# Spreading an expert's rows over all 52 slots of the gather and the scatter, instead of the lowest ones

## The chip, the cores and the metric

The kernel runs on one core of one Trainium2 chip. The metric is the device time of one execution in microseconds (us), the median of several runs. The core has five compute and issue engines (TensorE or PE, VectorE or DVE, ScalarE or ACT, GpSimd or POOL, SyncE or SP) and 16 DMA engines, which carry the transfers of every queue.

## What is computed

One layer of a streaming encoder for 384 tokens (256 prompt frames and 8 x 16 sample frames; 16 meta tokens run through the mixers only), all in float32. Cut to its parts:

```python
u = rmsnorm(h, norm1); p = u @ w_in                  # 2048 -> 8192
# mixer A: gated short convolution; mixer B: S5 state scan; both projected and gated
h = h + merged @ w_o
h = h + hier_moe(rmsnorm(h, norm2), ...)             # the part that the change touches
# hier_moe: the best of 4 groups, then the best 2 of its 8 experts; 32 experts in all
hg, hu = t @ w_gate[e], t @ w_up[e]                  # 2048 -> 256 each
out   += (silu(hg) * hu * gate) @ w_down[e]          # 256 -> 2048
y = rmsnorm(h, final_norm)
```

With 384 tokens and two experts for each there are 768 rows for 32 experts, 24 on average. The router run on the reference's inputs gives between 17 and 29 rows for an expert, and 42 and 32 for the experts 24 and 25. Sixteen experts have 17 to 24 rows, the other sixteen have 25 or more.

## The kernel before

**Stages.** The projections and the mixers come first; then `w_o` with the residual; then the router, in one go for all tokens (about 988 to 1009 us of the span); then the 32 experts one after another (to about 1590 us); then the sum of the two expert outputs of each token, the final norm and the output.

**Slots.** Each expert has C = 52 slots, which are the partitions 0 to 51 of the tile `xg`. The router counts, for each expert, the rank of a token among the tokens that chose it (L1748, L1749: ranks in `r(12, 14)`), and builds a one-hot matrix `oc` with `iota_c == rank` (L1750). `iota_c` is a row of 52 numbers, the same on all partitions, made by one POOL instruction (L1942); its entry p is the rank that goes to slot p, here p itself. A PE product of `oc` with the token numbers (L1161) gives `slots[p, e]`: which token sits in slot p of expert e, and which row of `ybuf` it goes to. A second product (L1223) places the scales of the rows in the same way. A slot without a token gets an index out of bounds (L1760). So an expert with n rows has them in the slots 0 to n-1.

**Per expert.** SP loads the weights (6 loads of 1 MB: `load_g` at L513 to L517 for `w_gate` and `w_up`, two halves each, `load_d` at L519 to L521 for `w_down`), each into one of six buffers. POOL gathers the rows: `gather_e` (L1964) copies the indices and issues one indirect DMA of 52 rows of 8 KB from `vbuf` to `xg` (L1953); indices out of bounds move no row. PE transposes the slots (L1176), ACT and DVE split them and the weights into a high and a low part (L800, L1766), PE multiplies (L1187), the scales and the gating follow, PE multiplies by `w_down` (L1207), ACT copies the result to `yo` (L819), and POOL scatters 52 rows of 8 KB to `ybuf` with one indirect DMA (L1959), again without the rows that are out of bounds. All compute works on 52 or 64 rows, whichever of them are filled.

**Order.** SP issues in program order, and each load waits for its buffer: a gate or up buffer is free when DVE has made its low part (semaphore `mlo`, L517), a down buffer when PE has multiplied by it (L521). In the loop SP issues the first two gate and up buffers of expert e+1, the two down buffers of e-1, then the last two gate and up buffers of e+1. The up half in the last of these, `mraw_b<-w_up`, is split by ACT and DVE and then used by PE; when DVE is done, the same buffer is loaded again. POOL issues the gather of e+1 and then the scatter of e-2.

**What the change touches.** The constant `C` (L39); the POOL block's `iota_c` (L1942) and the wait behind it (L1944); and the semaphore `cst`, which counts POOL's constants: PE waits for it at L1145 and DVE at L1717. The fourth and last step of that semaphore is `lst` (L1945).

```python
pool.iota(iota_c[:, :], pattern=[[1, C]], base=0, channel_multiplier=0, ...)        # L1942
TT(oc[t]..., iota_c[t, :]..., flat(r(12, 14))..., ALU.is_equal).then_inc(oc_done, 1)  # L1750, L1751
pool.indirect_dma_start(out=xg[0:C, :], in_=vbuf[:, :],
                        in_offset=bass.IndirectOffsetOnAxis(ap=idg[0:C, 0:1], axis=0), ...)   # L1953
```

Of the kernel before, what the change touches and what calls it, by code (L numbers as in the profile page):

```python
# [35 lines left out]
UK = 8  # L36
RAW, SPL = 2, 2
MRAW = 6
C = 52  # L39
CM = 68  # L40
EPS = 1e-6
TWO_PI_HI = 6.28125
# [6 lines left out]
def build(nc, ins, outs):  # L49
# [23 lines left out]
    Q = TN // TQ  # L73
    MORE = -(-TN // C)
    NITEM = MORE * NE
# [7 lines left out]
    with ctx:  # L83
# [3 lines left out]
        def sem(name):  # L87
            return ctx.enter_context(nc.semaphore(name))

        def dram(name, shape, dt=F32):  # L90
            return nc.dram_tensor(name, shape, dt, kind="Internal").ap()
# [3 lines left out]
        ybuf = dram("ybuf", (2 * TN, D))  # L95
        tab = dram("tab", (C * NITEM, 4), U32)

# [17 lines left out]
        base = (nc.sbuf_base + 31) // 32 * 32  # L115
        end = nc.sbuf_usable_end

        def at(name, off, shape, dt=F32):
            n = 4
            for s in shape[1:]:  # L120
                n *= s
            assert base + off + n <= end, (name, base + off + n, end)
            return nc.alloc_sbuf_tensor_at(name, shape, dt, offset=base + off)
# [89 lines left out]
        XL = 64  # L213
        assert C <= XL
        xT = at("xT", a_k + 1152, [P, KD, P], F32R)
        a_r = a_w
        sg = at("sg", a_r, [P, DE])
        act_ = at("act_", a_r + 1024, [P, DE])
        aT = at("aT", a_r + 2048, [P, 2, CM])
        gu = at("gu", a_r + 3648, [P, 2 * DE])  # L220
# [31 lines left out]
        iota_e = rt("iota_e", 10240, [P, NE])  # L252
        iota_c = rt("iota_c", 10560, [P, C])
        oc = rt("oc", 10784, [P, 2, Q, C])
        etog = rt("etog", 12512, [P, 2, Q, NE, 2])
# [5 lines left out]
        odn = at("odn", 2 * KD * DE * 4, [P, 2, D])  # L261
        oxT = at("oxT", a_m, [P, KD, C])
        oaT = at("oaT", a_m + KD * C * 4, [P, 2, C])
# [62 lines left out]
        cst = sem("cst")  # L326
# [5 lines left out]
        sc_out = sem("sc_out")  # L332
        m_in = [sem(f"m_in{s}") for s in range(MRAW)]
        mhi, mlo = sem("mhi"), sem("mlo")
# [19 lines left out]
        def ge(eng, s, v):  # L354

            if not (isinstance(v, int) and v <= 0):
                eng.wait_ge(s, v)
# [68 lines left out]
        XT += [(P, x_prompt[0][i * P:(i + 1) * P, :], L + i * P) for i in range(x_prompt.shape[1] // P)]  # L426
        XT += [(NB * L, x_sample.rearrange("b j d -> (b j) d"), NPC * L)]
        XR = [(src, c0) for _, src, c0 in XT[1:]]
        assert len(XT) == QX and NB * L == P and x_prompt.shape[1] % P == 0
        assert [c0 for _, c0 in XR] == [L + q * TQ for q in range(Q)]  # L430

        w_in_v = w_in[0].rearrange("(k p) n -> p k n", p=P)
# [24 lines left out]
        def _(sp):  # L457
# [10 lines left out]
            for g in range(NH2):  # L468
                load(n_xs + 2 * g, w_in_v, 0, g + XS)
                if g == 0:  # L470
                    for i, (n, src, _) in enumerate(XT):
                        sp.dma_start(xt[0:n, i, :], src).then_inc(x_in[i], 16)
                load(n_xs + 2 * g + 1, w_in_v, UK, g + XS)
                if g == 0:
                    for c, src in enumerate((b_re, b_im)):
                        sp.dma_start(bnat[:, c], src[0].rearrange("(s g) p h -> (g p) s h", g=2)).then_inc(b_in, 16)
                    for c, src in enumerate((state_re, state_im)):
                        sp.dma_start(srow[:, c], src[0].rearrange("b (s g) p -> (b s) (g p)", g=2)
                                      .rearrange("(m r) x -> r m x", m=2)).then_inc(s_in, 16)
                if g == 1:  # L480
                    for c, src in enumerate((c_re, c_im)):
                        for d in range(2):
                            sp.dma_start(crow[:, c, :, d * NP_:(d + 1) * NP_],
                                          src[0].rearrange("(m g) h p -> (g h) m p", g=P // NH)).then_inc(c_in, 16)
# [98 lines left out]
        def _(act):  # L583
# [226 lines left out]
            def ah(e):  # L810
                act.wait_ge(a_tr, e + 1)
                ge(act, dn_done, e)
                act.activation(aT[:, :, 0:C], PS[:, 1, 0:2 * CM].rearrange("p (k c) -> p k c", k=2)[:, :, 0:C],  # L813
                               ACT.Copy).then_inc(ah_done, 1)
# [63 lines left out]
            with act.If(over > 0):  # L878
                act.nop().then_inc(o_ye, 1)
                with act.Fori(0, (MORE - 1) * NE) as n:  # L880
                    act.wait_ge(o_tr, n + 1)
                    for b in range(4):
                        ins = act.activation(oxT[:, 4 * b:4 * b + 4, :],
                                             PS[:, 2 + b, 0:4 * CM].rearrange("p (k c) -> p k c", k=4)[:, :, 0:C],
                                             ACT.Copy)
# [3 lines left out]
                    act.wait_ge(o_at, n + 1)  # L889
                    act.activation(oaT[:, :, :], PS[:, 1, 0:2 * CM].rearrange("p (k c) -> p k c", k=2)[:, :, 0:C],  # L890
                                   ACT.Copy).then_inc(o_ac, 1)
# [22 lines left out]
        def _(pe):  # L914
# [139 lines left out]
            for g in range(ND2):  # L1054
                n = n_ga + 3 * g
# [23 lines left out]
            with pe.Fori(0, ND2 // 2) as i:  # L1079
                for h in range(2):  # L1080
                    n, g = n_gb + 6 * i + 3 * h, 2 * i + h
# [60 lines left out]
                logits(4 * NOB - 4 + f)  # L1142


            pe.wait_ge(cst, 4)  # L1145
            pe.wait_ge(es_done, 1)

            pe.matmul(PS[0:TQ, 7, 0:NE], lst[0:TQ, 0:TQ], esum[0:TQ, 0, :], start=True, stop=True,
# [19 lines left out]
            def xt_(e):  # L1168
# [3 lines left out]
                for b in range(2):  # L1172
                    for k in range(UK):
                        n = XS_ if k else CM
                        c = (UK * b + k) * P
# [17 lines left out]
            def at_(e):  # L1193
                pe.wait_ge(am_done, e + 1)
                ge(pe, ah_done, e)
                for k in range(2):
                    ins = pe.transpose(PS[:, 1, k * CM:(k + 1) * CM], act_[0:CM, k * P:(k + 1) * P],
                                       ident[0:CM, 0:CM])
# [88 lines left out]
        def _(dve):  # L1287
# [276 lines left out]
            for i in range(NH2):  # L1564
                n = n_cv + 4 * i
# [23 lines left out]
            for g in range(NH2):  # L1589
                n = n_xb + 2 * g  # L1590
# [28 lines left out]
            for g in range(ND2):  # L1619
                n = n_ga + 3 * g  # L1620
# [93 lines left out]
            bc = lambda ap, n: ap.unsqueeze(2).to_broadcast([TQ, Q, n])  # L1714
            flat = lambda ap: ap.rearrange("p a q -> p (a q)")
            iot = lambda n: iota_e[t, 0:n].unsqueeze(1).to_broadcast([TQ, Q, n])
            dve.wait_ge(cst, 4)  # L1717
            dve.wait_ge(htr, 4 * NOB)
            R(dve.tensor_copy(lg[t], PS[t, 3, 0:Q * NR].rearrange("p (q n) -> p q n", q=Q)))

# [160 lines left out]
        def _(pool):  # L1881
# [3 lines left out]
                               pattern=[[-1, P]], channel_multiplier=1).then_inc(idn, 1)  # L1885
# [43 lines left out]
            for q, (src, _) in enumerate(XR):  # L1929
# [4 lines left out]
                      allow_small_or_imprecise_dtypes=True).then_inc(tk_done, 1)  # L1934
# [4 lines left out]
            pool.memset(one[:, :], 1.0).then_inc(cst, 1)  # L1939
            pool.iota(iota_e[:, :], pattern=[[1, NE]], base=0, channel_multiplier=0,  # L1940
                      allow_small_or_imprecise_dtypes=True).then_inc(cst, 1)
            pool.iota(iota_c[:, :], pattern=[[1, C]], base=0, channel_multiplier=0,  # L1942
                      allow_small_or_imprecise_dtypes=True).then_inc(cst, 1)
            pool.wait_ge(cst, 3)  # L1944
            pool.affine_select(out=lst[:, :], in_=one[:, :], compare_op=ALU.is_gt, fill=0.0, base=0,  # L1945
                               pattern=[[1, P]], channel_multiplier=-1).then_inc(cst, 1)
            pool.wait_ge(htr, 4 * NOB)
# [93 lines left out]
```

## Time and profile before

| what | value |
|---|---|
| time, median of 3 runs | 1630.37 us (1630.3, 1630.37, 1633.0) |
| time of the profiled execution | 1634.83 us |
| its span, first to last instruction | 1632.9 us |
| PE busy | 1495.2 us (92%) |
| DVE busy | 940.5 us (58%) |
| ACT busy | 681.9 us (42%) |
| POOL busy | 419.3 us (26%) |
| moved by DMA | 343.50 MB, mean 210 GB/s |

The span is one execution seen by the hardware profiler. A busy share is an average over stages with different limits, so it doesn't say which engine sets the end: for that one reads the chain of waits that ended last, and the waits of one stage. Queue q1 carries what SP issues (the weights), q10 what ACT issues, q0 what POOL issues (the gathers and scatters among it).

### The profile page before, as it was taken

How to read it: one execution, taken by the hardware profiler on the slowest of the kernel's cores; microseconds unless marked ns; L12 is line 12 of the kernel's file. 1: busy time of each engine (PE TensorE's matmuls, PEld its weight loads, DVE VectorE, ACT ScalarE, POOL GpSimd, SP SyncE). 2: the span in 40 equal slices, each digit the busy share in tenths (PEclk: the TensorE clock that was granted, in tenths of full speed). 3: DMA queues.
4: the chain of work that ended last, by engine and by line, in shares of the span. 5: the costliest groups of instructions: out<-in, count | busy, mean ns of one | idle time of the engine just before them, and what ended most of it. 6: DMA issues, size and time to landing. Idle time of an engine off the chain costs nothing.

```text
span 1632.9 us, 20271 instructions
## 1 busy us (share of the span) xinstructions
PE 1495.2 (92%) x7374; PEld 1177.9 (72%) x7374; DVE 940.5 (58%) x1231; ACT 681.9 (42%) x662; POOL 419.3 (26%) x560
## 2 busy tenths in 40 slices
PE   3898999979999999999999995899999998999993
PEld 3788999978999999999988884455455444545541
DVE  3667856878858444333353336766665655656524
ACT  4322322223232223222232224766666666666631
POOL 1297899931990000000000002211111111111100
PEclk9999999989999999999999997999999999999997
DMA  6323343323443445444443335899999999999955
GB/s 183 78 78 105 104 119 114 104 85 98 131 118 113 129 137 164 153 128 128 128 155 138 133 123 221 319 394 374 383 377 358 386 372 369 369 378 376 370 190 231
DMA packets 167231, 343.50 MB, mean 210 GB/s; under 512 B 25442, under 2 KB 112674, under 8 KB 155256
## 3 DMA queue, kind: packets, MB, share of 16 engines
q1 hardware_dynamic: 154672, 321.80, 56.6%
q0 software_dynamic: 5632, 15.96, 2.7%
q10 hardware_dynamic: 6872, 4.99, 1.0%
q8 instruction: 37, 0.61, 0.2%
q14 instruction: 18, 0.15, 0.0%
HBM read 336.89 MB, written 20.50 MB: 219 GB/s over the span
## 4 chain that ended last, share of the span: by engine, by line
PE 55%; DMA 25%; DVE 12%; ACT 5%; issue 2%; ACTq 0%; POOL 0%; SPq 0%; DVEq 0%; POOLq 0%
PE PS L984 39%; DMA mraw_b<-w_up 23%; PE PS L1099 8%; DVE mLg L1766 4%; ACT mHg L800 3%; PE PS L1207 2%; DVE spL L1295 1%; PE PS L1187 1%; PE PS L1001 1%; PE PS L945 1%; DMA vbuf<-xt 1%; PE PS L1013 1%; PE PS L966 1%; DMA ldrow<-log_dt 1%; ACT spH L601 0%
## 5 line engine op out<-in xcount | busy, mean ns | idle before, releaser
L984 PE MATMUL PS<-uHL,spH 128*128 128x384 f32 (+1 forms) x1984 | 522.8, 345 | 14.1 <-DVE spL L1295 13.1
L1295 DVE TENSOR_TENSOR spL<-raw,spH 128x2048 fp32r<-128x2048 f32 x100 | 236.0, 2360 | 301.2 <-ACT spH L601 300.1
L984 PEld LDWEIGHTS PS<-uHL,spH 128*128 128x128 f32 x1984 | 365.4, 190 | 28.6 <-issue 19.4
L601 ACT ACTIVATE spH<-raw 128x2048 fp32r<-128x2048 f32 x100 | 191.3, 1913 | 406.3 <-PE PS L984 315.0
L984 PE MATMUL PS<-uHL,spL 128*128 128x384 f32 (+1 forms) x992 | 339.7, 342 | 0.0
L1187 PE MATMUL PS<-mHg,xT 128*128 128x512 f32 x512 | 214.3, 419 | 35.1 <-DVE mLg L1766 35.1
L1207 PE MATMUL PS<-mraw_b,aT 128*68 128x512 f32 x512 | 228.3, 599 | 2.0 <-ACT aT L813 2.0
L1766 DVE TENSOR_TENSOR mLg<-mraw_b,mHg 128x2048 fp32r<-128x2048 f32 x64 | 146.4, 2292 | 125.3 <-ACT mHg L800 125.1
L1187 PE MATMUL PS<-mLg,xT 128*64 128x512 f32 x512 | 209.2, 409 | 0.0
L984 PEld LDWEIGHTS PS<-uHL,spL 128*128 128x128 f32 x992 | 189.5, 191 | 0.0
L1766 DVE TENSOR_TENSOR mLg<-mraw_a,mHg 128x2048 fp32r<-128x2048 f32 x64 | 143.8, 2288 | 70.3 <-ACT mHg L800 69.9
L1187 PEld LDWEIGHTS PS<-mHg,xT 128*128 128x128 f32 x512 | 101.8, 199 | 92.7 <-DVE mLg L1766 44.8
L1207 PEld LDWEIGHTS PS<-mraw_b,aT 128*68 128x68 f32 x512 | 69.5, 140 | 135.2 <-issue 130.5
L800 ACT ACTIVATE mHg<-mraw_b 128x2048 fp32r<-128x2048 f32 x64 | 122.0, 1910 | 101.4 <-DMA mraw_b<-w_gate 55.2
L800 ACT ACTIVATE mHg<-mraw_a 128x2048 fp32r<-128x2048 f32 x64 | 118.9, 1906 | 27.4 <-PE PS L1187 27.2
L984 PE MATMUL PS<-tHL,spH 128*128 128x384 f32 x512 | 130.2, 335 | 0.0
L1959 POOL DMA_INDIRECT ybuf<-yo,ids x32 | 30.5, 952 | 304.4 <-ACT yo L819 296.5
L1099 PE MATMUL PS<-spH,mHL 128*128 128x512 f32 x384 | 98.8, 393 | 1.1 <-DVE spL L1295 1.1
L984 PEld LDWEIGHTS PS<-tHL,spH 128*128 128x128 f32 x512 | 92.5, 188 | 0.6 <-issue 0.6
L1187 PEld LDWEIGHTS PS<-mLg,xT 128*64 128x64 f32 x512 | 72.2, 141 | 21.6
L984 PE MATMUL PS<-tHL,spL 128*128 128x384 f32 x256 | 85.7, 335 | 0.0
L1099 PEld LDWEIGHTS PS<-spH,mHL 128*128 128x128 f32 x384 | 71.2, 188 | 15.8 <-issue 1.5
(326 smaller groups left out, 1668.4 us busy)
## 6 DMA issues: line engine op xcount, KB each, us to landing
raw<-w_in SPq DMA_DIRECT2D x64, 1024.0 KB, 5.8
mraw_b<-w_down SPq DMA_DIRECT2D x64, 1024.0 KB, 11.9
mraw_a<-w_gate SPq DMA_DIRECT2D x32, 1024.0 KB, 12.0
mraw_a<-w_up SPq DMA_DIRECT2D x32, 1024.0 KB, 12.5
mraw_b<-w_gate SPq DMA_DIRECT2D x32, 1024.0 KB, 13.2
mraw_b<-w_up SPq DMA_DIRECT2D x32, 1024.0 KB, 13.5
raw<-w_o SPq DMA_DIRECT2D x16, 1024.0 KB, 5.0
raw<-w_conv_out SPq DMA_DIRECT2D x8, 1024.0 KB, 5.6
```

The source lines that it names most:

```text
L601: act.activation(spH[:, s, :], raw[:, s, :], ACT.Copy).then_inc(hi_done, 1)
L800: act.activation(mHg[:, i, :], mraw[i], ACT.Copy).then_inc(mhi, 1)
L945: ins = pe.matmul(PS[:, B_X + k % 4, c0:c0 + n], xt[0:n, i, k * P:(k + 1) * P], dg[0:n, i, 0:n], start=True, stop=True, skip_group_check=True)
L966: ins = pe.matmul(PS[:, m, 0:T], PT[w][:, n, c + m * P:c + (m + 1) * P], uHL[:, a, k, :], start=k == 0 and (w, a) == (0, 0), stop=k == KD ...
L984: ins = pe.matmul(PS[:, b + m, 0:rhs.shape[3]], PT[w][:, s, k * UW + m * P:k * UW + (m + 1) * P], rhs[:, a, k0 + k, :], start=first and k ...
L1001: pe.matmul(PS[:, b, 0:T], BT[32 * s:32 * s + 32, ft, c, :], xs[32 * s:32 * s + 32, ft, :], start=True, stop=True).then_inc(bu_done, 1)
L1099: ins = pe.matmul(PS[:, b + q, :], mHL[:, a, 4 * kk + k, q * P:(q + 1) * P], PT[w][:, w_s, k * OW:(k + 1) * OW], start=kk == 0 and k == 0 ...
L1187: ins = pe.matmul(PS[0:m, 0, 0:2 * DE], xT[:, half * UK + k, 0:m], MG[w][:, 2 * half:2 * half + 2, k * DE:(k + 1) * DE], start=half == 0 a ...
L1207: ins = pe.matmul(PS[0:CM, 4 + c, :], aT[:, k, :], mraw[4 + k][:, c * 512:(c + 1) * 512], start=k == 0, stop=k == 1)
L1295: dve.tensor_tensor(spL[:, s, :], raw[:, s, :], spH[:, s, :].bitcast(F32), ALU.subtract).then_inc(lo_done, 1)
L1766: TT(mLg[:, i, :], mraw[i], mHg[:, i, :].bitcast(F32), ALU.subtract).then_inc(mlo, 1)
L1959: pool.indirect_dma_start(out=ybuf[:, :], out_offset=bass.IndirectOffsetOnAxis(ap=ids[0:C, 0:1], axis=0), in_=yo[0:C, :], in_offset=None, ...
```

## The change

`iota_c` is made by two instructions in place of one, and no longer counts 0, 1, 2, ... Its first 28 entries are four runs of seven numbers with step 8 (0, 8, ..., 48; 1, 9, ..., 49; 2, ..., 50; 3, ..., 51), its last 24 entries four runs of six numbers (4, 12, ..., 44; 5, ..., 45; 6, ..., 46; 7, ..., 47). So the ranks 0 to 7 go to the slots 0, 7, 14, 21, 28, 34, 40 and 46, the ranks 8 to 15 to the slots next above (1, 8, 15, ...), and so on: the rank r goes to the slot 7 (r mod 8) + r div 8 where r mod 8 is below 4, and to 28 + 6 (r mod 8 - 4) + r div 8 else. Everything behind it (slots, scales, gather, scatter) follows the new order. Since POOL makes one constant more, the three waits on `cst` count one higher.

```diff
 C = 52
+CG = 6
+assert C == 8 * CG + 4
...
-            pe.wait_ge(cst, 4)
+            pe.wait_ge(cst, 5)
...
-            dve.wait_ge(cst, 4)
+            dve.wait_ge(cst, 5)
...
-            pool.iota(iota_c[:, :], pattern=[[1, C]], base=0, channel_multiplier=0,
-                      allow_small_or_imprecise_dtypes=True).then_inc(cst, 1)
-            pool.wait_ge(cst, 3)
+            for at0, base, n in ((0, 0, CG + 1), (4 * (CG + 1), 4, CG)):
+                pool.iota(iota_c[:, at0:at0 + 4 * n], pattern=[[1, 4], [8, n]], base=base, channel_multiplier=0,
+                          allow_small_or_imprecise_dtypes=True).then_inc(cst, 1)
+            pool.wait_ge(cst, 4)
```

## Rows read from the trace of the kernel before

**Rows 1.** The page: DMA over 40 slices, the chain that ended last by engine and line.

```profile
DMA  6323343323443445444443335899999999999955
...
PE 55%; DMA 25%; DVE 12%; ACT 5%; issue 2%; ACTq 0%; POOL 0%; SPq 0%; DVEq 0%; POOLq 0%
PE PS L984 39%; DMA mraw_b<-w_up 23%; PE PS L1099 8%; DVE mLg L1766 4%; ACT mHg L800 3%; PE PS L1207 2%; DVE spL L1295 1%; PE PS L1187 1%; PE PS L1001 1%; PE PS L945 1%; DMA vbuf<-xt 1%; PE PS L1013 1%; PE PS L966 1%; DMA ldrow<-log_dt 1%; 
```

**Rows 2.** The chain in order of time, experts' stage: start us, us, what.

```profile
1002.97 5.78 DMA xg<-vbuf,idg
...
1048.16 11.86 DMA mraw_b<-w_up
...
1225.26 14.50 DMA mraw_b<-w_up
...
1239.78 1.92 ACT mHg L800
...
1241.73 2.30 DVE mLg L1766
...
1244.07 5.56 PE PS L1187 x16
1249.63 1.42 PE PS L1176 x16
1251.05 7.03 PE PS L1207 x16
...
1546.39 14.14 DMA mraw_b<-w_up
...
1564.85 3.95 PE PS L1187 x16
```

**Rows 3.** DMA queues and issues, 1100 to 1500 us: packets, MB, share of 16 engines; median us to landing.

```profile
q1 hardware_dynamic: 30862, 141.26, 93.8%
q0 software_dynamic: 3583, 8.60, 6.0%
...
mraw_b<-w_up SPq DMA_DIRECT2D x23, 1024.0 KB, 13.5
```

**Rows 4.** DMA queues from 1566.95 to 1567.26 us, then from 1567.26 to 1567.57 us.

```profile
q0 software_dynamic: 6, 0.05, 37.1%
...
q0 software_dynamic: 6, 0.05, 37.4%
```

**Rows 5.** DMA queues from 1566.6 to 1568 us, then from 1479.9 to 1482.5 us.

```profile
q0 software_dynamic: 80, 0.19, 33.5%
...
DMA packets 269, 1.09 MB, mean 421 GB/s; under 512 B 48, under 2 KB 48, under 8 KB 223
...
q0 software_dynamic: 75, 0.34, 31.9%
```

**Rows 6.** DMA queues from 151.4 to 151.9 us, a load of 16 rows into 16 partitions.

```profile
q10 hardware_dynamic: 32, 0.07, 59.9%
```

**Rows 7.** Waits from 1100 to 1500 us: who waited for whom, us in total, times, longest.

```profile
ACT mHg L800 <- DMA mraw_b<-w_gate: 43.6, 20, 3.2
...
ACT mHg L800 <- DMA mraw_b<-w_up: 35.6, 22, 3.2
...
ACT mHg L800 <- PE PS L1187: 12.0, 7, 1.8
```

**Rows 8.** Timeline of the router: start us, us, instruction, idle time before it.

```profile
984.02 0.18 POOL L1942 IOTA iota_c<- 128x52 f32 x1
...
984.27 0.73 POOL L1945 TENSOR_SCALAR_AFFINE_SELECT lst<-one 128x128 bf16<-128x128 bf16 x1
...
988.39 0.27 DVE L1719 COPY lg<-PS 128x108 f32<-128x108 f32 x1 [1.39 <-PE PS L1117]
...
992.99 0.18 PE L1148 MATMUL PS<-esum,lst 128*128 128x32 bf16 x1 [4.70 <-DVE esum L1740]
```

## Prediction

> **What bounds the kernel now.** Three views, in this order. The page's DMA slices show the last third of the span, where the experts run, with the DMA engines at nine tenths or more, and its chain gives 23% of the span to a single load, `mraw_b<-w_up`, more than any line but the projections' matmuls [rows 1]. The chain in order of time shows what that is: from 1048.16 us on the same loop comes back, a w_up load (11 to 16 us), ACT's high part (1.92), DVE's low part (2.30), and the next load into the freed buffer [rows 2]. Counting to the start of the last half product at 1564.85 us there are 29 rounds, 27 with the load at their end and two with PE (the one at 1244.07 is shown). So a round takes (1564.85 - 1048.16) / 29 = 17.82 us. PE alone would need 2 x 3.95 for the two gate and up halves, 1.42 for the transposes and 7.03 for the down product, 16.35 us [rows 2]. The waits of the stage agree: ACT waited 43.6 + 35.6 us for weights to land, and 12.0 us for PE to free its split tile [rows 7].
>
> Now why a load takes 13.5 us in the median [rows 3]. In 400 us, 141.26 + 8.60 MB moved, 375 GB/s, with the 16 engines taken for 99.8% of the time [rows 3]. But a stretch of the same stage reached 421 GB/s [rows 5]. So "busy" here is partly packets that wait, and some engines limit the rest. Which ones, the scatter from 1566.6 us tells, which had no weights beside it. It shows 80 packets [rows 5]: 64 places (52 slots, filled up to 64) and 16 completions. Its rows ran in rounds: six packets in 0.31 us, then six more in the next 0.31 us, 37% of 16 engines each [rows 4]. 37.4% of 16 x 0.31 us, divided by six, makes 0.309 us for a row of 8 KB. This expert has 23 rows. Spread over 16 engines they would need two rounds; they took four, six engines at a time. I read this as four neighbouring slots for each engine: slots 0 to 3 on the first, 4 to 7 on the second, and so on.
>
> **The change part by part.** *Load of an engine.* A 1 MB load gives each of 16 engines 64 KB, as much as eight rows, so the six loads of an expert take 48 x 0.309 = 14.83 us of each engine. The first four engines also carry four gathered and four scattered rows of every expert: 56 x 0.309 = 17.30 us. The round is 17.82 us, so these four have almost nothing left, while an average engine has 51 x 0.309 = 15.76. Before, the rows of the 32 experts in one direction are 128, 128, 128, 128, 114, 79, 42 and few on the engines in order. After, with the slots of the diff and the row counts of the reference's inputs, they are 112, 34, 73, 65, 37, 89, 8, 93, 65, 24, 84, 65, 19. The first engine stays the fullest, since the ranks 0, 8, 16 and 24 all fall into its slots 0 to 3; it loses one row each way in the sixteen experts that have 24 rows or fewer.
>
> *Price of a row in this stage.* q0 took 6.0% of 16 x 400 us, 384 us, for 8.60 MB, which are 1050 rows; its other 2533 packets are small (one unfilled place or completion each, some 0.01 us, about 25 us): 0.34 us for a row [rows 3]. Saved on the fullest engine: 16 x 2 x 0.34 = 10.9 us. Of the 29 rounds 27 end with the load, so 0.93 of it counts, 10.1 us; and where PE comes to end last something is given back (a half product behind a wait took 5.56 us, another 3.95 [rows 2]). I take 9 us.
>
> *Between two engines on the same partitions.* Slots from 32 up are now filled for nearly every expert, by other engines than the ones that fill slots 0 to 20. Before, only one expert has more than 32 rows, so the trace hardly shows the cost of that. Lower end: its scatter, with 42 rows (0.34 MB) of which ten lie in slots 32 and up, took 31.9% of 16 x 2.6 us, 13.3 us, for 42 rows: 0.316 us each, no stretch at all [rows 5]; so 0. Upper end: the load of `cvrow` writes 16 rows of 4 KB into 16 neighbouring partitions from all 16 engines. It took 59.9% of 16 x 0.5 us, 4.79 us, 0.30 us each against half of 0.309, 1.9 times as long [rows 6]. If every row of the ninth engine (65) held up the first for its whole length, that would be 65 x 0.309 = 20 us more. I take 0: in `cvrow` many writers together took twice their time, here it is two.
>
> The Trainium skill speaks against the change here ("SBUF — State Buffer", the section on Door 1, the DMA port swizzle): partitions p and p + 32 share one port of the memory, and a transfer over 64 partitions measured hardly faster than one over 32. By that rule the slots 32 to 35 use the port through which the first engine writes its weights; the sum would be -10.9 + 20 = +9 us instead of -9. No run here shows a write that tells.
>
> *The rest.* POOL makes one constant more: two instructions of 28 and 24 numbers for one of 52, which took 0.18 us [rows 8]; between 0 and 0.18 us more. `lst` then ends at about 985.2 us instead of 985.0, and the waits that count it end on other things: DVE goes on at 988.39 behind a PE result, PE at 992.99 behind DVE [rows 8]. With 3 us of cover it costs nothing, and without cover 0.18 us. The first gather stands on the chain with 5.78 us [rows 2]; its longest engine has three rows instead of four, -0.3 us. The last scatter has 26 rows, so four in the first engine as before. The compute works on all 52 slots as before.
>
> **Sum.** -9.0 - 0.3 = -9.3 us, from 1634.8 us of the profiled execution (span 1632.9) to 1625.5. That execution lies 4.5 us over the median of the runs, 1630.4. So I give 1621 us for the median.
>
> **The rivals.** *Slower: the writes of two engines meet.* Place: the slots from 32 up, filled by the ninth to thirteenth engines, where they hold up the weights of the first five. Price: up to 20 us against 10.9 saved, so 1639 us; it decides from the point where such a row costs the first engine more than half its length, 0.17 us (65 x 0.17 = 11). For it: `cvrow`'s 1.9 times. Against it: the 42-row scatter at full pace, though that one reads the memory.
>
> *No change: the first engine isn't the limit, or the slots don't decide.* If the weight stream is held by something all engines share, only the total counts, which stays. For it: 99.8% taken on average [rows 3]. Against it: 421 GB/s in the same stage [rows 5]. The change would also not do what it says if rows were dealt out after the empty slots are dropped; both readings give four rows per engine before. Either gives 1630 us.
>
> *More than forecast.* Now four engines stall each for itself and the load waits for the last of them. With one of them left, the next fullest engine (93 rows for 128) sets a bound: 35 x 2 x 0.34 = 24 us. Half of that, 12 us for the rounds on the chain, and a little more gives 1616 or less.
>
> **How the numbers follow.** A measurement of this kernel can tell about 0.2%, 3.3 us, from no change. The forecast with its larger variant has 0.58 (the larger alone 0.13); no change 0.20; the meeting writes 0.22, nearly all of it slower. Range: 1611 (about 19 us, most of the 24) to 1636, which takes in no change and the meeting writes up to two thirds of their net price of 9 us; left out are the rest of those and little below. The forecast's own range is 1614 to 1626. Faster 0.57, same 0.21, slower 0.22.
>
> **What would show it.** Right: the round falls to about 17.5 us, the w_up load's median from 13.5 to about 13.2, moved GB/s in the stage up by 2%, POOL's scatter without weights in three or four rounds with more than six packets in the first; the `oc` product at the same time as before. Meeting writes: w_up loads longer, more packet time per row for q0 (over 0.4 us). Wrong altogether: same rounds of six packets in that scatter, or the round at 17.8 us in spite of the spread.

## The result and the profile after

The changed kernel took 1641.97 us in the median of four runs (1640.1 to 1644.73), the kernel before 1630.42 us beside it: a ratio of 1.0067, with a 95% interval from 1.0054 to 1.0079. It is slower by 11.5 us, where 9 us less were forecast; 1642 us also lies outside the range of 1611 to 1636 us. The way that came true is the rival on the meeting writes, which gave 1639 us.

The profiled execution took 1640.1 us with a span of 1638.2 us. The one of before lay 4.5 us over its median, this one lies 1.9 us under its own, so between the two traces only 5.3 us are to be found. All lines stand four or five further down (L1187 is now L1191, L800 is L804, L1953 is L1958, L1959 is L1964).

The page first: the DMA slices of the last third and the two rows of the chain, by engine and by line.

```profile
DMA  6323343333433346434444426999999999999955
...
PE 54%; DMA 26%; DVE 12%; ACT 5%; issue 2%; ACTq 0%; POOL 0%; DVEq 0%; SPq 0%; POOLq 0%
PE PS L988 39%; DMA mraw_b<-w_up 24%; PE PS L1103 8%; DVE mLg L1770 4%; ACT mHg L804 4%; DVE spL L1299 1%; PE PS L1211 1%; PE PS L1005 1%; PE PS L949 1%; PE PS L1191 1%; DMA vbuf<-xt 1%; PE PS L1017 1%; PE PS L970 1%; DMA ldrow<-log_dt 1%; 
```

The same load bounds the kernel, with 24% of the span instead of 23% [rows 1]. Now the chain in order of time in the experts' stage (start us, us, what), from the first gather to the last scatter:

```profile
1001.22 5.48 DMA xg<-vbuf,idg
...
1062.13 14.28 DMA mraw_b<-w_up
1076.44 1.93 ACT mHg L804
1078.38 2.31 DVE mLg L1770
1080.71 15.28 DMA mraw_b<-w_up
...
1554.72 12.87 DMA mraw_b<-w_up
...
1571.92 3.95 PE PS L1191 x16
...
1594.72 3.77 DMA ybuf<-yo,ids
```

There are 28 w_up loads from the one at 1062.13 to the one at 1554.72, and now every round ends with one: (1571.92 - 1062.13) / 28 = 18.21 us, against 17.82 [rows 2]. From the first gather to the last half product it takes 1571.92 - 1001.22 = 570.7 us, and 1564.85 - 1002.97 = 561.9 before: 8.8 us more. The first gather is 0.3 us shorter, as forecast.

The DMA queues from 1100 to 1500 us (packets, MB, share of 16 engines; for the load, the median us to landing) and the waits of ACT in the same stretch (us in total, times, longest):

```profile
DMA packets 33857, 147.33 MB, mean 368 GB/s; under 512 B 4610, under 2 KB 4610, under 8 KB 27139
...
q1 hardware_dynamic: 30337, 138.92, 93.7%
q0 software_dynamic: 3520, 8.41, 6.4%
...
mraw_b<-w_up SPq DMA_DIRECT2D x23, 1024.0 KB, 13.9
```

```profile
ACT mHg L804 <- DMA mraw_b<-w_up: 47.1, 22, 3.1
ACT mHg L804 <- DMA mraw_b<-w_gate: 46.4, 22, 3.4
...
ACT mHg L804 <- PE PS L1191: 9.7, 7, 1.8
```

In the same 400 us, 2.5 MB less came in, though the engines count as taken all the time in both [rows 3]. ACT waited 93.5 us for weights instead of 79.2 [rows 7]. The packets of q0 took 6.4% of 6400 us, 410 us, for 8.41 MB; less some 25 us for the small ones that is 0.375 us for each of 1027 rows, against 0.34. The prediction had named over 0.4 us as the sign of meeting writes; the mean stays below it because only one of the two directions got slower.

Summed over the packets of all 32 gathers, a gathered row took 0.38 us before (from 0.31 to 0.50, by gather) and 0.45 us after (0.33 to 0.57); a scattered row took 0.31 and 0.32 us. Here is one gather of 26 rows for the same expert, one of the faster ones before (0.32 us a row), in windows of 6 us from a little after its issue; first the kernel before:

```profile
DMA packets 619, 2.48 MB, mean 414 GB/s; under 512 B 87, under 2 KB 87, under 8 KB 545
...
q0 software_dynamic: 80, 0.21, 9.1%
```

and the changed kernel:

```profile
DMA packets 583, 2.16 MB, mean 360 GB/s; under 512 B 83, under 2 KB 83, under 8 KB 556
...
q0 software_dynamic: 80, 0.21, 12.4%
```

The same 80 packets took 12.4% of 96 us, 11.9 us, instead of 8.7 us, and the weights beside them came more slowly. The scatter shows nothing of the kind: one of 29 rows, beside weights, in the kernel before,

```profile
q0 software_dynamic: 77, 0.23, 24.8%
```

and for the same expert in the changed kernel:

```profile
q0 software_dynamic: 79, 0.24, 26.3%
```

In windows of 2.30 and 2.25 us these are 9.1 and 9.5 us, for 28 and 29 rows (one row of the first lies outside its window): about 0.31 us for a row, small packets aside, in both.

Last, the scatter of 23 rows that showed how the rows are dealt out [rows 4, 5], in the changed kernel, its first 0.31 us and then all of it (1573.7 to 1575.3 us):

```profile
q0 software_dynamic: 43, 0.08, 87.1%
...
q0 software_dynamic: 80, 0.19, 39.4%
```

Ten rows (0.08 MB) begin in this 0.31 us, where six (0.05 MB) began before. So the rows are spread over more engines, as the diff says, and this agrees with four neighbouring slots for each engine. The 87% is not a count of engines: the view counts a packet whole where it starts, and some of these took long. Yet this scatter took 39.4% of 25.6 us, 10.1 us, for the 23 rows that took 33.5% of 22.4 us, 7.5 us, before: without weights beside it, it does stretch. Three of its rows start from 1574.01 to 1574.05 us:

```profile
q0 software_dynamic: 4, 0.02, 283.1%
```

283.1% of 16 x 0.04 us are 0.60 us for each of the three, twice the 0.31 us of a row before.

### The profile page after: what moved, and what is told of

The parts are those of the page before. It is cut to its first block, busy times and chain, and to the rows that moved or that the text cites. A ratio compares the mean times of both kernels' runs of the same rounds, so it can differ in the third digit from the quotient of the medians.

```text
span 1638.2 us, 20272 instructions
## 1 busy us (share of the span) xinstructions
PE 1490.8 (91%) x7374; PEld 1175.2 (72%) x7374; DVE 943.0 (58%) x1231; ACT 681.3 (42%) x662; POOL 420.4 (26%) x561
## 4 chain that ended last, share of the span: by engine, by line
PE 54%; DMA 26%; DVE 12%; ACT 5%; issue 2%; ACTq 0%; POOL 0%; DVEq 0%; SPq 0%; POOLq 0%
PE PS L988 39%; DMA mraw_b<-w_up 24%; PE PS L1103 8%; DVE mLg L1770 4%; ACT mHg L804 4%; DVE spL L1299 1%; PE PS L1211 1%; PE PS L1005 1%; PE PS L949 1%; PE PS L1191 1%; DMA vbuf<-xt 1%; PE PS L1017 1%; PE PS L970 1%; DMA ldrow<-log_dt 1%; ACT spH L605 0%
## 5 line engine op out<-in xcount | busy, mean ns | idle before, releaser
L988 PEld LDWEIGHTS PS<-uHL,spH 128*128 128x128 f32 x1984 | 364.0, 190 | 28.3 <-issue 19.3
L1191 PE MATMUL PS<-mHg,xT 128*128 128x512 f32 x512 | 213.9, 418 | 44.6 <-DVE mLg L1770 44.6
L1191 PE MATMUL PS<-mLg,xT 128*64 128x512 f32 x512 | 209.1, 408 | 0.0
L1191 PEld LDWEIGHTS PS<-mHg,xT 128*128 128x128 f32 x512 | 101.3, 198 | 102.7 <-DVE mLg L1770 55.3
L804 ACT ACTIVATE mHg<-mraw_b 128x2048 fp32r<-128x2048 f32 x64 | 122.0, 1910 | 121.7 <-DMA mraw_b<-w_gate 61.0
L804 ACT ACTIVATE mHg<-mraw_a 128x2048 fp32r<-128x2048 f32 x64 | 119.2, 1906 | 23.5 <-PE PS L1191 23.0
L1964 POOL DMA_INDIRECT ybuf<-yo,ids x32 | 30.4, 950 | 316.7 <-ACT yo L823 305.9
L1191 PEld LDWEIGHTS PS<-mLg,xT 128*64 128x64 f32 x512 | 72.1, 141 | 21.4
## 6 DMA issues: line engine op xcount, KB each, us to landing
mraw_a<-w_gate SPq DMA_DIRECT2D x32, 1024.0 KB, 12.4
mraw_a<-w_up SPq DMA_DIRECT2D x32, 1024.0 KB, 12.9
```

What stands on the lines that cost most here:

```text
L804: act.activation(mHg[:, i, :], mraw[i], ACT.Copy).then_inc(mhi, 1)
L988: ins = pe.matmul(PS[:, b + m, 0:rhs.shape[3]], PT[w][:, s, k * UW + m * P:k * UW + (m + 1) * P], rhs[:, a, k0 + k, :], start=first and k ...
L1191: ins = pe.matmul(PS[0:m, 0, 0:2 * DE], xT[:, half * UK + k, 0:m], MG[w][:, 2 * half:2 * half + 2, k * DE:(k + 1) * DE], start=half == 0 a ...
L1964: pool.indirect_dma_start(out=ybuf[:, :], out_offset=bass.IndirectOffsetOnAxis(ap=ids[0:C, 0:1], axis=0), in_=yo[0:C, :], in_offset=None, ...
```

## The experiments

All of them are built on the kernel before, and their times stand beside its own runs on the same chip (1631.4 to 1632.4 us in the median). Where `iota_c` is made by more instructions, the waits on `cst` count higher, which the diffs leave out. Two theories stand against each other. *Meeting writes* (theory A in the expectations): gathered rows that one engine writes into slots 32 and up hold up the engine that writes 32 partitions below. *No limit by one engine* (theories B and C): the first engine's load is not what counts, and the spread costs for another reason, or only the total of the traffic counts.

A way of counting helps: the rows that the first engine has itself, both ways, and the gathered rows in the slots 32 to 35. Before: 128 x 2 + 4 = 260. Changed: 112 x 2 + 65 = 289.

**e1_low32: the same spread, in the lowest 32 slots alone.** The ranks go over eight engines in turn, to the slots 0, 4, ..., 28, 1, 5, ...; the first engine has 112 rows each way, as in the changed kernel, and only the one expert with 42 rows fills slots from 32 up: 112 x 2 + 4 = 228.

```diff
-            pool.iota(iota_c[:, :], pattern=[[1, C]], base=0, channel_multiplier=0,
+            pool.iota(iota_c[:, 0:32], pattern=[[1, 8], [8, 4]], base=0, channel_multiplier=0,
...
+            pool.iota(iota_c[:, 32:52], pattern=[[1, 20]], base=32, channel_multiplier=0,
```

> Ranks 0 to 31 are dealt out over the slots 0, 4, ..., 28, then 1, 5, ..., 29 and so on, so eight engines carry the rows and no row but those of one expert lies in slot 32 or above. The first engine has 112 rows each way (128 before). Theory A (the fullest engine sets the pace, and a gathered row in slot p + 32 holds up the engine that writes slots p): 2 x 16 rows fewer at 0.34 us, about 11 us faster than the kernel before, some 1619 us. Theory B (spreading rows over more engines itself costs, whichever slots): slower than before, about as the changed kernel, 1640 us. Theory C (only the total of the traffic counts): as before, 1630 us.

Measured: 1623.66 us against 1631.44, ratio 0.9956 (0.9943 to 0.9969), 7.8 us faster. DMA queues, 1100 to 1500 us:

```profile
DMA packets 35259, 153.21 MB, mean 383 GB/s; under 512 B 4804, under 2 KB 4804, under 8 KB 28313
...
mraw_b<-w_up SPq DMA_DIRECT2D x22, 1024.0 KB, 13.2
```

So the part of the change that the forecast paid for, the first engine's 16 rows each way, is worth 7.8 us, and the signs that the prediction named for it are there: the load at 13.2 us and 2% more GB/s. The changed kernel has the same 112 rows on its first engine and takes 18.3 us more. Between them stand only the slots from 32 up.

**e2_pairs: every block of four ranks beside one 32 slots further up.** The ranks 0 to 3 go to the slots 0 to 3, 4 to 7 to 32 to 35, 8 to 11 to 4 to 7, 12 to 15 to 36 to 39, and so on. The first engine keeps its 128 rows, and now meets 128 gathered ones: 128 x 2 + 128 = 384.

```diff
-            pool.iota(iota_c[:, :], pattern=[[1, C]], base=0, channel_multiplier=0,
+            pool.iota(iota_c[:, 0:24], pattern=[[8, 6], [1, 4]], base=0, channel_multiplier=0,
...
+            pool.iota(iota_c[:, 24:32], pattern=[[1, 8]], base=44, channel_multiplier=0,
...
+            pool.iota(iota_c[:, 32:52], pattern=[[8, 5], [1, 4]], base=4, channel_multiplier=0,
```

> Rows stay in blocks of four neighbouring slots, but the blocks go to the slots 0, 32, 4, 36, 8, 40, ... in turn. No engine has more rows than before (128 each way). Theory A: each gathered block in 32 and up holds up the block 32 below, 128 more row times on the first and second engine, up to 124 x 0.34 = 42 us slower than before, 1672 us. Theory B and C, and a theory of the fullest engine alone: as before, 1630 us.

Measured: 1662.82 us, ratio 1.0192 (1.0178 to 1.0207), 31.4 us slower: 0.25 us for each of the 124 rows more in the count. DMA queues, 1100 to 1500 us:

```profile
DMA packets 32615, 142.02 MB, mean 355 GB/s; under 512 B 4461, under 2 KB 4461, under 8 KB 26100
...
q1 hardware_dynamic: 29248, 134.17, 92.4%
q0 software_dynamic: 3367, 7.85, 6.6%
...
mraw_b<-w_up SPq DMA_DIRECT2D x22, 1024.0 KB, 15.0
```

No engine carries more rows than the fullest one before, and yet the load takes 15.0 us. The theory without a limit by one engine has nothing for this.

**e3_high: the slots 32 to 51 first, then 20 to 31, then 0 to 19.** As many rows on the fullest engine as before, now the ninth. Its rows meet the first engine's weights, but hardly any rows of the first engine.

```diff
-            pool.iota(iota_c[:, :], pattern=[[1, C]], base=0, channel_multiplier=0,
+            pool.iota(iota_c[:, 32:52], pattern=[[1, 20]], base=0, channel_multiplier=0,
...
+            pool.iota(iota_c[:, 20:32], pattern=[[1, 12]], base=20, channel_multiplier=0,
...
+            pool.iota(iota_c[:, 0:20], pattern=[[1, 20]], base=32, channel_multiplier=0,
```

> Rows stay in blocks of four neighbouring slots, but fill the slots 32 to 51 first, then 20 to 31. No engine has more rows than before, and no two blocks of the same expert lie 32 slots apart (but for the expert with 42 rows). If a row written into slots p + 32 competes with the weights that another engine writes into the partitions p: the row takes twice as long for its own engine too, 128 x 0.34 = up to 42 us slower, 1672 us. If only two rows meet, not a row and the weights: as before, 1630 us.

Measured: 1647.16 us, ratio 1.0092 (1.0078 to 1.0107), 15.7 us slower. That is between the two expectations and fits neither: the ninth engine's own 256 rows are as many as the first had before, and the first now counts 4 x 2 + 128 = 136, so the count should have given no change; a price for the place alone should have given as much as in e2_pairs.

**e4_snake: e1_low32 with the ranks 24 to 31 in falling order.** In e1_low32 the first engine gets the ranks 0, 8, 16 and 24, the lowest of each eight. Here it gets 31 in place of 24, and the fullest engine has 98 rows each way: 196, with up to four met rows 200.

```diff
+            pool.iota(iota_c[:, 0:32].rearrange("p (k r) -> p k r", r=4)[:, :, 3], pattern=[[-1, 8]], base=31,
```

> As e1_low32, but the ranks 24 to 31 go to the eight engines in falling order, so the fullest engine has 98 rows each way. Theory A: 30 rows fewer each way than before at 0.34 us, 20 us if the load is on the chain in every round, less where PE (16.35 us a round) comes to end last: 1612 to 1616 us. Theory B: slower than before, as e1_low32. Theory C: 1630 us.

Measured: 1615.74 us, ratio 0.9903 (0.9889 to 0.9918), 15.7 us faster than before and 26 us faster than the changed kernel. DMA queues, 1100 to 1500 us:

```profile
DMA packets 35727, 155.71 MB, mean 389 GB/s; under 512 B 4843, under 2 KB 4843, under 8 KB 28601
...
q1 hardware_dynamic: 32047, 146.85, 94.8%
q0 software_dynamic: 3680, 8.86, 6.3%
...
mraw_b<-w_up SPq DMA_DIRECT2D x23, 1024.0 KB, 13.2
```

Sixty rows less in the count, 0.26 us each. The fullest engine is the limit, as the prediction had it, and a better spread that stays under slot 32 beats both kernels.

**The gathers and the scatters by themselves.** The next four runs leave one direction out, with the slots of before and with those of e2_pairs. In the two without gathers the gathers' indices are all out of bounds, so no row is fetched and the experts work on zeros. In the two without scatters the scatters' indices are, so no expert's result is stored, and the last sums read rows of `vbuf`.

```diff
-            R(TS(tok1[:, :], tokf[:, :], 1.0, None, ALU.add))
+            R(TS(tok1[:, :], tokf[:, :], float(FAR + 1), None, ALU.add))
```

```diff
-                    sp.dma_start(yk[:, q, k, :], ybuf_v[k, :, q, :]).then_inc(yk_in[q], 16)
+                    sp.dma_start(yk[:, q, k, :], vbuf_v[:, q, :]).then_inc(yk_in[q], 16)
...
-                R(TS(tok2[:, kk, :], tokf[:, :], float(kk * TN + 1), None, ALU.add))
+                R(TS(tok2[:, kk, :], tokf[:, :], float(FAR + 1), None, ALU.add))
```

> The kernel before with every gather index out of bounds: the gathers are issued but move no row (the experts work on zeros), the scatters stay. The first four engines lose 128 row times each: up to 128 x 0.34 = 43 us faster than the kernel before, and PE's 16.35 us a round allows 29 x (17.82 - 16.35) = 43 us, so about 1590 to 1600 us. If the rows were not what holds the weights, 1630 us.

> The slots of e2_pairs, with every gather index out of bounds: only the scatters read blocks that lie 32 slots apart. If only writes into the partitions meet: the same as before_nogath, within 3 us. If reads meet as writes do: up to 31 us (what e2_pairs lost) slower than before_nogath.

> The kernel before with every scatter index out of bounds: the scatters are issued but move no row (the last sums read vbuf instead of ybuf), the gathers stay. As before_nogath by the load of the engines: about 1590 to 1600 us.

> The slots of e2_pairs, with every scatter index out of bounds: only the gathers are left, and write blocks that lie 32 slots apart. If the writes meet: the first engine has 48 + 4 + 4 row times a round, as many as in the kernel before, so about 1625 to 1635 us, some 30 us over before_noscat. If it is the reads: the same as before_noscat.

Measured, beside 1632.19 us for the kernel before:

| | slots of before | slots of e2_pairs | difference |
|---|---|---|---|
| no gathers | 1588.80 us, 0.9737 (0.9718 to 0.9756) | 1590.79 us, 0.9742 (0.9720 to 0.9764) | 2.0 us |
| no scatters | 1600.51 us, 0.9809 (0.9785 to 0.9833) | 1634.49 us, 1.0013 (1.0003 to 1.0024) | 34.0 us |

Without gathers the kernel can't get much faster than this: PE is busy for 396.8 of 400 us in before_nogath, and its 16.35 us a round allow the 43 us that were gained. So a small hold-up by the scatters could hide behind PE, and the 2.0 us alone don't exclude it (one as large as that of the gathers would show). The packets of q0 speak without PE; 1100 to 1500 us, before_nogath, then pairs_nogath:

```profile
q0 software_dynamic: 3951, 4.75, 3.3%
...
q0 software_dynamic: 3920, 4.86, 3.3%
```

About 580 and 590 rows took the same packet time. With the scatters alone the places of the rows hardly matter; with the gathers alone they cost all that e2_pairs cost, and 0.27 us for each of the 124 rows. The DMA issues tell the same (times, median us from issue to landing, whole span). The gathers of before_noscat, then of pairs_noscat:

```profile
xg<-vbuf,idg POOLq DMA_INDIRECT x32, 7.6
```

```profile
xg<-vbuf,idg POOLq DMA_INDIRECT x32, 8.7
```

and the scatters of before_nogath, then of pairs_nogath:

```profile
ybuf<-yo,ids POOLq DMA_INDIRECT x32, 6.9
```

```profile
ybuf<-yo,ids POOLq DMA_INDIRECT x32, 7.0
```

A gather writes the partitions that the weights are written to as well; a scatter reads them. Writes meet, and reads beside weights don't show it.

**e5_unpaired: blocks as in e2_pairs, but no two of them 32 apart.** The blocks of four go to the slots 0, 44, 4, 48, 20, 24 and 28 in turn.

```diff
-            pool.iota(iota_c[:, :], pattern=[[1, C]], base=0, channel_multiplier=0,
+            pool.iota(iota_c[:, 0:8], pattern=[[8, 2], [1, 4]], base=0, channel_multiplier=0,
...
+            pool.iota(iota_c[:, 44:52], pattern=[[8, 2], [1, 4]], base=4, channel_multiplier=0,
...
+            pool.iota(iota_c[:, 20:32], pattern=[[1, 12]], base=16, channel_multiplier=0,
...
+            pool.iota(iota_c[:, 8:20], pattern=[[1, 12]], base=28, channel_multiplier=0,
...
+            pool.iota(iota_c[:, 32:44], pattern=[[1, 12]], base=40, channel_multiplier=0,
```

> As e2_pairs, every second block of four goes to a high slot, but not 32 above a filled one: the blocks go to the slots 0, 44, 4, 48, 20, 24, 28 in turn, so the partitions 12 to 19, which the high blocks would share, hold no rows (but for experts with over 28). Fullest engine as before, 128 each way. If the distance of 32 between two filled blocks is what cost e2_pairs its 31 us: no more than e3_high, whose high blocks met weights alone, 1630 to 1647 us. If any alternation of low and high slots costs as much: as e2_pairs, 1663 us.

Measured: 1644.88 us against 1632.01, ratio 1.0083 (1.0065 to 1.0101), 12.9 us slower: as e3_high, and not as e2_pairs. So 18 of the 31 us of e2_pairs go with the distance of 32 between two filled blocks; the other 13 go with gathered rows from slot 32 up that have hardly any gathered rows below them. The packets of the gathers stand in the same order: a row took 0.38 us before, 0.39 in e1_low32 and e4_snake, 0.44 in e3_high and e5_unpaired, 0.51 in e2_pairs.

**high_nogath and high_noscat: e3_high with one direction left out**, in the same two ways, to see whether its 16 us are writes too.

> The slots 32 to 51 first, as in e3_high, with gathers that move no rows (the experts work on zeros). If e3_high's 16 us come from the gathered rows, written into partitions 32 to 51 while weights are written: within 3 us of the 1588.8 us that the old slots took without gathers. If scattered rows, read from there, count as well: about half of the 16 us more, 1597 us or above.

> The slots 32 to 51 first, as in e3_high, with scatters that move no rows (the last sums read other rows). If the gathered rows cost alone: 13 to 16 us over the 1600.5 us that the old slots took without scatters, 1613 to 1617 us. If writes and reads share the cost of e3_high: about 8 us over, 1608 us.

Measured: 1589.46 us without gathers (0.9734, 0.9718 to 0.9751), 0.7 us over the slots of before; 1622.46 us without scatters (0.9935, 0.9918 to 0.9952), 22 us over. The part that e3_high had left unexplained is a matter of the gathers alone as well. That the 22 us are more than the 16 us with scatters was not expected; how the two directions share the engines stays open.

## Why the prediction was wrong

**What bounds the kernel: right.** The w_up load ends the rounds, and the fullest DMA engine limits the load. e1_low32 and e4_snake show it from one side, fewer rows on that engine and less time; the runs with a direction left out from the other: 43 us less without gathers, 32 us less without scatters, which is 0.34 and 0.25 us for each of the first engine's 128 rows. Both are more than the 17 us that the 6.3 MB of one direction take at 375 GB/s, so it isn't the total alone; and the 43 us are all that PE allowed.

**Four neighbouring slots for each engine: right**, as far as the scatter tells, in which ten rows begin in 0.31 us instead of six; the experiments, which were laid out by it, came out as blocks of four would have it.

**The price of a row: right, a little high.** 32 rows were taken at 0.34 us, 9 us after what is given back; e1_low32, which has this part alone, gained 7.8 us, 0.24 us a row.

**POOL's constants, the first gather: right.** The gather on the chain is 0.3 us shorter; that this is for its three rows on an engine instead of four isn't shown, since the first gather of e3_high, with four, took 5.40 us. The second constant costs nothing, as forecast: in the timeline of the changed kernel (start us, us, instruction, idle time before it) DVE still goes on behind PE's result, with 1.41 us of idle time where there had been 1.39 [rows 8].

```profile
986.33 0.27 DVE L1723 COPY lg<-PS 128x108 f32<-128x108 f32 x1 [1.41 <-PE PS L1121]
```

**The last scatter: wrong by a little.** It was held to be as before and took 3.77 us instead of 3.16, and with no weights beside them rows 32 apart do slow each other: e5_unpaired, which pairs none of these rows, took 3.21.

**The step that failed: "I take 0"** for two engines that write partitions 32 apart. The text gave 0 to 20 us. Measured, it is the changed kernel against e1_low32: the same 112 rows on the first engine and 61 more rows met, 18.3 us apart, 0.30 us for each (19.3 us where each is taken against its own runs of before, 11.5 lost and 7.8 gained). That is nearly the upper end. The step had two pieces of evidence and chose the wrong one. The scatter of 42 rows at full pace [rows 5] was the nearest row by its place in the stage, and was noted as one that reads the memory; the load of `cvrow` [rows 6], which took 1.9 times as long, was the only row with writes. The reason for the lower end, "here it is two", was an argument and rested on no row. With the one that writes, the text's own sum gives +9 us, the rival's 1639; its two terms, 10.9 us saved and 20 lost, measured 7.8 and 19.3. Since the price decided the sign (it decides from 0.17 us a row), 0.22 was too little for that rival.

The Trainium skill ("SBUF — State Buffer", Door 1, the DMA port swizzle) has partitions p and p + 32 on one port, and the prediction worked out +9 us by it. For writes the runs agree: 11.5 us for the change, and 18 us between e2_pairs and e5_unpaired, which differ in that distance between filled blocks. For the scatters beside weights they don't show it: 2 us between the slots of e2_pairs and those of before, without gathers.

**The rivals.** *No change* falls with e1_low32 and e4_snake; the 99.8% of taken engines that spoke for it are in part packets that wait, since the changed kernel shows 100.1% at 368 GB/s and e4_snake 101.1% at 389. *More than forecast* (one engine left to stall, 12 us) isn't shown: e1_low32 gained less than forecast.

**Open.** Why gathered rows from slot 32 up cost 13 to 16 us where hardly any gathered rows lie 32 below (e3_high, e5_unpaired), while the kernel before has as many rows in the slots 0 to 19. The profile doesn't show which engine writes which partitions of a weight load. If one engine wrote its part of a load into partitions that lie 32 apart, the rows of the kernel before would meet no other engine's writes there and those of e3_high and e5_unpaired would, and one cause would cover all runs; that is argued, and no run tests it. Nor can the runs tell the place from the engine: if each engine has four neighbouring slots, the slots from 32 up always go by the ninth to the thirteenth. And why some gathers of the kernel before are slow too, with slots that no other gathered row meets: eight of the 32 took over 0.45 us a row. This is one of them, of 25 rows, in 6 us:

```profile
DMA packets 510, 1.93 MB, mean 322 GB/s; under 512 B 83, under 2 KB 83, under 8 KB 465
...
q0 software_dynamic: 80, 0.21, 13.1%
```

It took 12.6 us of packet time, more than the gather of 26 rows shown from the changed kernel. The cause stays open.

## What to carry to other kernels

When a stream of weights keeps all DMA engines busy, look for the fullest engine: rows of an indirect transfer fall on the engines in blocks of four slots, and here spreading 24 rows over eight engines, with the turn reversed in the last pass, was worth 15.7 us of 1631. By these runs, spread them over partitions 0 to 31 only, and don't let two engines write 32 partitions apart: that cost 18 us here, more than the spread gained. And where an unknown price decides the sign, weigh the row that does the same thing (a write for a write) above the row that is nearest in time.

## What the runs showed of the hardware

Writes into partitions 32 apart hold each other up: if the whole loss is put on the gathered rows that meet others, for 0.25 to 0.30 us each, nearly the 0.31 us of a row (e2_pairs; the changed kernel against e1_low32). Reads beside weights don't show it: a scattered row took 0.31 us before and 0.32 in the changed kernel. Reads do when nothing else runs: rows of 0.60 us instead of 0.31 in the scatter of 23 rows, and in the last scatter on the chain 3.77 us in the changed kernel, against (start us, us, what) the kernel before, e5_unpaired, which pairs no blocks here, and e2_pairs, which pairs them:

```profile
1589.35 3.16 DMA ybuf<-yo,ids
...
1602.07 3.21 DMA ybuf<-yo,ids
...
1616.44 4.31 DMA ybuf<-yo,ids
```

A DMA engine that counts as taken may be waiting: q1 and q0 together come to 99% at 355 GB/s (e2_pairs) and to 101% at 389 GB/s (e4_snake).
